# State-space layers of a decoder trunk: the order of VectorE's work beside the z projection, and which unit does which decode step

## The chip, the cores and the metric

The kernel runs on one core of a Trainium2 chip. The metric is the device time of one execution, in microseconds. A core has five engines with queues of their own: TensorE (PE), VectorE (DVE), ScalarE (ACT), GpSimd (POOL) and SyncE (SP, which only issues DMAs here). They work side by side and meet at semaphores. SBUF is the memory on the chip; PSUM has eight banks (`bank[0]` to `bank[7]`) into which TensorE writes.

## The reference

One inference step of a trunk of four layers, for a prompt of 256 tokens and for 8 decode sequences of one token with the same weights: layers 0 and 3 are Mamba-2 state-space layers, layer 1 is sparse attention, layer 2 is HGRN2, and each is followed by a mixture of experts. The change is in the state-space layers, whose mixer is, cut to what matters:

```python
proj = u @ w_in                       # columns: z (2048), xbc (3072), dt (32)
xbc = silu(causal_dwconv(xbc))        # xs (2048), B and C (4 groups of 128 each)
dt = softplus(dt_raw + dt_bias); a = -exp(a_log)
# prompt, in 2 chunks of 128 tokens, for each group of 8 heads
y_diag = (C B^T * decay) @ (xs * dt)
states = B^T @ (decay_end * xs * dt)
y_off  = (C @ h_prev) * exp(acum)
# decode, for each of 8 sequences: h = h * exp(dt a) + (dt xs) B;  y = sum(h * C)
y = y_diag + y_off + xs * d_skip
out = rmsnorm(y * silu(z), norm_g) @ w_out
```

## The kernel before

Everything is in fp32 and laid out with channels on the partitions: a tile is 128 channels by 264 tokens (256 of the prompt, 8 of decode). `ssd_layer` (line 510) holds a state-space layer. One block of code for each engine (SP line 615, GpSimd 687, TensorE 739, ScalarE 924, VectorE 1084) spells out that engine's order by hand; the engines meet at counting semaphores, which `x.at(k)` names by how often they have been raised. An engine does its list strictly in order.

**First part: the xBC projection.** TensorE makes 25 tiles (`tile(0)` to `tile(24)`, line 742: dt, then 24 tiles of B, C and x), each of 8 matmuls, into banks 0 to 2 in turn. A tile may start when the one three before it has been taken out of its bank. For each, ScalarE's `conv(p)` (line 926) and VectorE's `conv(p)` (line 1088) do the convolution. Between them, six of the 16 decode steps are done, one at each p of `IN_X` (14, 16, ..., 24).

**Second part: the z projection.** TensorE makes 16 tiles more, in `UNITS` = 8 units of two; unit u belongs to chunk u % 2 and head group u // 2 of the prompt. In unit u TensorE does, in this order (lines 896 to 906): the first tile; `turn_x(u+1)`, four transposes of x for the next unit into bank 3; `sums` in units 4 and 6; `states(u)`; `inter(u//2)` in odd units; the second tile; and `rows(u)`, 16 matmuls of y_diag into bank 4 (line 844). Then come the output projection `out(t)` (line 857) and the end of the norm.

Who must wait for whom around the change:

- `turn_x(u+1)` needs `weigh(u)` (VectorE, line 1134: x of unit u out of bank 3, multiplied by two weights), since it writes the same bank. `weigh(u+1)` needs `turn_x(u+1)`.
- `rows(u)` needs `attend(u)` (VectorE, line 1147: the decay matrix times C B^T, 128 x 1024 in place) and, since it writes bank 4, `take_rows(u-1)` (VectorE, line 1164: y_diag of the unit before is added out of bank 4). `attend(u)` needs ScalarE's `decay(u)` (line 966).
- `step(i)` (VectorE, line 1115) is one decode step for 128 channels: 8 operations of 128 x 128 on state i, then `sum_y(i-1)` (line 1129, the reduction of the step before). It needs state i in SBUF and multiplied by its decay, which is ScalarE's `scale(i)` (line 951). GpSimd's `read_state(i)` (line 694) then multiplies state i by C, and `sum_y(i)` needs that.
- SP's `store_state(i)` (line 623) writes state i out after its step and then has `load_state(i+3)` fetch a later one: four states are in SBUF at a time (`HB` = 4). SP also sends the weights (`W.send`), `load_group(3)` after store 7, and, in odd units, `load_start(u//2+2)` (line 629), which waits for `y_linked`: for group 2 until `gate(0)` has added the decode part.
- `gate(g)` (VectorE, line 1178) multiplies y by silu(z); ScalarE's `gain(g)` (line 998) follows it, and `out(0)` needs `gain(3)` for its last four matmuls.
- ScalarE in unit u (lines 1048 to 1068): the copy of the first z tile out of its bank (line 949); `load_decay`; in even units from 2 on `zed_out` (line 994, a Silu, with a load of ScalarE's table of functions ahead of it), in odd ones from 3 on `gain`; then the scales of this unit; `keep_state` in even units; the copy of the second z tile; `skip(u)`; and `decay(u+2)` and `decay(u+3)` in even units. One scale, `scale(6)`, comes ahead of unit 0, so the scales of unit u begin one step after the one with which VectorE's unit u begins.

How many decode steps a unit does is the table `IN_Z` (line 522), which VectorE, ScalarE, GpSimd and SP all go by: 2 in units 0 and 1, 1 in the others. VectorE's unit u before (lines 1234 to 1247) is: `weigh(u+1)`, `take_rows(u-1)`, `attend(u+1)`, in odd units `end_state`, then the steps, then `gate` in even units. `attend(0)` stands ahead of unit 0, after all of the first part. Steps 6 and 7 are in unit 0, 8 and 9 in unit 1, 10 in unit 2, and so on to 15 in unit 7.

Of the kernel before, what the change touches and what calls it, by code (L numbers as in the profile page):

```python
# [509 lines left out]
def ssd_layer(env, count, j, layer):  # L510
# [7 lines left out]
    UNITS = 2 * NG  # L518
    XBC, ZED = 1, 1 + NCH
    ABUF = 4  # L520
    IN_X = (14, 16, 18, 20, 22, 24)
    IN_Z = (2, 2, 1, 1, 1, 1, 1, 1)
    first = W.used
    n = f"s{j}_"

# [43 lines left out]
    with ExitStack() as st:  # L569
# [43 lines left out]
        with core.block() as block:  # L613
            @block.sync
            def _(sp):
# [51 lines left out]
                for u in range(UNITS):  # L667
                    for _ in range(IN_Z[u]):
                        store_state(i)
# [414 lines left out]
            def _(dve):  # L1084
# [3 lines left out]
                def conv(p):  # L1088

                    c = channel(p)  # L1090
                    o, ps = xbc[:, c], bank[p % 3]
                    dve.wait_ge(*conv_begun.at(p))
                    for k in (2, 1, 0):
                        s = 3 - k
                        ins = nc.vector.scalar_tensor_tensor(out=o[:, s:LP], in0=ps[:, 0:LP - s], scalar=par("conv_w", (j * NCH + c) * 4 + k),  # L1095
                                                             in1=o[:, s:LP], op0=ALU.mult, op1=ALU.add)
                        if k:
                            ins.then_inc(*y_summed.one())
                            dve.wait_ge(*y_summed.now())
                    ins.then_inc(*tile_taken.one())  # L1100
# [46 lines left out]
                def attend(u):  # L1147

                    g = u // 2
                    dve.wait_ge(*decayed.at(u + 1))  # L1150
                    nc.vector.tensor_tensor(acb[:, u % ABUF], acb[:, u % ABUF],
                                            cb[:, u % 2, 128 * g:128 * g + 128].rearrange("p (o l) -> p o l", o=1).to_broadcast([128, 8, 128]),
                                            ALU.mult).then_inc(*att_done.one())
# [61 lines left out]
                dve.wait_ge(*dt_act.at(5))  # L1215
                nc.vector.tensor_tensor(stack[32:64, :], s1[:, 0:LP], dtT[:, 0:LP], ALU.mult).then_inc(*stack_done.one())
                for p in range(3, ZED):
                    conv(p)
                    if p % 4 == 0:
                        conv_dec(p // 4 - 1)  # L1220
                    if p == 9:
                        dve.wait_ge(*conv_silu.at(2))
                        nc.vector.tensor_copy(bcp.rearrange("p (k b) -> p k b", k=8), xbc[:, CI:NCH, LP:T]).then_inc(*bc_packed.one())
                    if p == IN_X[0]:
                        dve.wait_ge(*nat_copied.at(1))
                        dve.wait_ge(*ac_sent.at(1))
                        dve.wait_ge(*e1_sent.at(1))
                    if p in IN_X:
                        step(IN_X.index(p))
                    if p == 22:  # L1230
                        weigh(0)
                attend(0)
                i = len(IN_X)
                for u in range(UNITS):
                    if u + 1 < UNITS:
                        weigh(u + 1)
                    if u >= 1:
                        take_rows(u - 1)
                    if u + 1 < UNITS:
                        attend(u + 1)  # L1240
                    if u % 2:
                        end_state(u // 2)
                    for _ in range(IN_Z[u]):
                        step(i)
                        i += 1
                    if u % 2 == 0 and u:
                        gate(u // 2 - 1)
                sum_y(CI - 1)
# [2509 lines left out]
```

## Time and profile before

| | us |
|---|---|
| median of 3 runs | 1976.16 |
| lowest, highest | 1972.54, 1976.35 |
| span of the profiled execution (first to last instruction) | 1970.9 |
| TensorE busy in the span | 1898.9 |
| VectorE, ScalarE, GpSimd busy | 842.2, 632.7, 120.6 |

The profiled execution is one more execution of the same program; its own time outside the profiler is not recorded, and its span lies 5.3 us below the median of the three runs. In the trace, a line of the timeline is a run of like instructions of one engine: the start in us, the time from the first start to the last end, the engine, the line of the code, the operation, and what it writes and reads (`late`, a memory for weights, holds most of the arrays of this stage: states, decay matrices, weighed x); "[2.75 <-DVE late L1151]" says that the engine sat idle for 2.75 us before it and what released it. Instructions of one engine overlap a little at their ends, so that the next starts about 0.1 us (on TensorE 0.17 us) before the one ahead is over. PEclk is the granted clock of TensorE as a share of 2.4 GHz; 0.5 is 1.2 GHz.

### The profile page before, as it was taken

Reading aid. Unit: us, or ns where it says so; the run is one execution under the profiler, and the core shown is the slowest. Engines: PE = TensorE matmul, PEld = TensorE weight load, DVE = VectorE, ACT = ScalarE, POOL = GpSimd, SP = SyncE. Lnnn points to the kernel's source line nnn. Section 1 sums busy time; section 2 is a strip of 40 time slices with the busy share of each in tenths; the row PEclk is TensorE's granted clock in tenths of the full one; section 3 lists DMA queues with packets and bytes.
Section 4 is the critical chain, followed back from the end, with each engine's and each line's share of the span. In section 5 each row is a group of like instructions: output and inputs, shape, how many; then the busy total and the mean of one; then the engine's idle time right before and its main releaser. Section 6 shows DMA issues by size and latency. Waiting matters only on the chain. (4 is left out here: it accounts for less than half of the span.)

```text
span 1970.9 us, 28426 instructions
## 1 busy us (share of the span) xinstructions
PE 1898.9 (96%) x11011; PEld 1187.7 (60%) x11011; DVE 842.2 (43%) x2016; ACT 632.7 (32%) x1480; POOL 120.6 (6%) x100
## 2 busy tenths in 40 slices
PE   9999999999999887899999999999999999999998
PEld 7877764444778555654445887644437877764343
DVE  4699243332112338343332363333314699242332
ACT  3489121112112216321112334211113489221111
POOL 0233000000100000000000000000000233000000
PEclk9999999999999868999999999999999999999999
DMA  9888959999837887679999468599997788959998
GB/s 331 254 300 256 366 214 421 420 420 399 276 112 247 288 257 291 235 282 420 422 421 358 148 214 335 219 421 420 421 412 243 241 301 256 363 201 421 421 421 329
DMA packets 243169, 629.67 MB, mean 319 GB/s; under 512 B 14185, under 2 KB 169113, under 8 KB 193353
## 3 DMA queue, kind: packets, MB, share of 16 engines
q1 hardware_dynamic: 231176, 613.88, 82.9%
q0 software_dynamic: 2368, 8.48, 1.4%
q10 hardware_dynamic: 9472, 5.28, 0.9%
q8 instruction: 96, 1.57, 0.3%
q14 instruction: 57, 0.46, 0.1%
HBM read 600.39 MB, written 35.56 MB: 323 GB/s over the span
## 5 line engine op out<-in xcount | busy, mean ns | idle before, releaser
L760 PE MATMUL bank<-uT,ring 128*128 128x264 f32 x1280 | 300.8, 394 | 3.6 <-DVE s_xbc L1095 3.5
L760 PEld LDWEIGHTS bank<-uT,ring 128*128 128x128 f32 x1280 | 244.7, 194 | 53.0 <-issue 7.6
L1785 PE MATMUL bank<-late,e_room 128*64 128x512 f32 x1216 | 267.1, 594 | 0.1
L1785 PEld LDWEIGHTS bank<-late,e_room 128*64 128x64 f32 x1216 | 85.8, 137 | 170.7 <-issue 167.8
L1623 DVE TENSOR_TENSOR e_room<-e_room,bank 128x512 f32<-128x512 f32 x32 | 22.0, 687 | 366.4 <-PE bank L1785 366.4
L1785 PE MATMUL bank<-ring,e_room 128*64 128x512 f32 x768 | 169.3, 593 | 0.0
L1829 PE MATMUL bank<-late,e_room 128*64 128x512 f32 x640 | 143.5, 596 | 5.8 <-DMA late<-in_moe_w 3.0
L1958 ACT ACTIVATE e_room<-bank 128x512 f32<-128x512 f32 x32 | 19.1, 597 | 319.3 <-PE bank L1785 319.3
L857 PE MATMUL bank<-s_xbc,ring 128*128 128x264 f32 x512 | 116.4, 388 | 3.8 <-ACT s_xbc L1002 3.8
L1785 PEld LDWEIGHTS bank<-ring,e_room 128*64 128x64 f32 x768 | 54.5, 137 | 108.3 <-issue 108.3
L1636 DVE TENSOR_TENSOR xT<-xT,bank 128x512 f32<-128x512 f32 x112 | 69.4, 682 | 112.9 <-PE bank L1857 112.9
L3214 PE MATMUL bank<-uT,ring 128*128 128x264 f32 x512 | 117.2, 388 | 0.0
L857 PEld LDWEIGHTS bank<-s_xbc,ring 128*128 128x128 f32 x512 | 96.6, 190 | 23.3 <-ACT s_xbc L1002 4.6
L3214 PEld LDWEIGHTS bank<-uT,ring 128*128 128x128 f32 x512 | 96.1, 190 | 17.5 <-issue 1.0
L1095 DVE SCALAR_TENSOR_TENSOR s_xbc<-bank,params,s_xbc 128x255 f32<-128x255 f32 x144 | 69.1, 481 | 71.7 <-ACT s_xbc L935 68.2
L1829 PEld LDWEIGHTS bank<-late,e_room 128*64 128x64 f32 x640 | 42.6, 136 | 89.7 <-issue 63.3
L1972 ACT ACTIVATE e_room<-bank,e_room 128x512 f32<-128x512 f32 x56 | 38.5, 687 | 158.6 <-PE bank L1829 156.5
L703 POOL TENSOR_TENSOR late<-late 128x1024 f32<-128x1024 f32 x32 | 75.6, 2362 | 168.4 <-DVE late L1124 168.4
L1829 PE MATMUL bank<-ring,e_room 128*64 128x512 f32 x384 | 85.5, 594 | 0.0
L958 ACT ACTIVATE late<-late,s_ddb 128x128 f32<-128x128 f32 x256 | 77.6, 390 | 7.2 <-DMA late<-in_ssm 7.2
L1124 DVE SCALAR_TENSOR_TENSOR late<-late,s_dtb 128x128 f32<-128x128 f32 x256 | 75.5, 366 | 0.3
L2467 PE MATMUL bank<-uT,ring 128*128 128x264 f32 x320 | 74.7, 390 | 0.0
(552 smaller groups left out, 2544.0 us busy)
## 6 DMA issues: line engine op xcount, KB each, us to landing
late<-in_moe_w SPq DMA_DIRECT2D x232, 1024.0 KB, 18.3
ring<-in_moe_w SPq DMA_DIRECT2D x144, 1024.0 KB, 15.1
ring<-in_m_w_in SPq DMA_DIRECT2D x40, 1024.0 KB, 8.7
late<-in_ssm SPq DMA_DIRECT2D x32, 512.0 KB, 6.8
out_ssm_s<-late SPq DMA_DIRECT2D x32, 512.0 KB, 4.1
ring<-in_m_w_out SPq DMA_DIRECT2D x16, 1024.0 KB, 9.0
late<-in_cache_cmp SPq DMA_DIRECT2D x64, 256.0 KB, 4.6
ring<-in_h_w_in SPq DMA_DIRECT2D x16, 1024.0 KB, 6.5
```

The source lines that it names most:

```text
L703: nc.gpsimd.tensor_tensor(tmp[:, i % 2], hbuf[:, i % HB], cg[:, g % 2], ALU.mult).then_inc(*h_read.one())
L760: mm = nc.tensor.matmul(bank[p % 3][:, 0:T], W.view(s, KT, 256)[:, k, c:c + 128], uT[:, k], start=(k == 0), stop=(k == KT - 1))
L857: mm = nc.tensor.matmul(bank[t % 4][:, 0:T], W.view(s, CI, 128)[:, k], xbc[:, k], start=(k == 0), stop=(k == CI - 1))
L958: a = nc.scalar.activation(h, h, ACT.Copy, scale=ddb[:, i, NB + b:NB + b + 1])
L1095: ins = nc.vector.scalar_tensor_tensor(out=o[:, s:LP], in0=ps[:, 0:LP - s], scalar=par("conv_w", (j * NCH + c) * 4 + k), in1=o[:, s:LP], o ...
L1124: add = nc.vector.scalar_tensor_tensor(out=h, in0=bg[:, g % 2, b], scalar=dtb[:, i, b:b + 1], in1=h, op0=ALU.mult, op1=ALU.add)
L1636: nc.vector.tensor_tensor(xT[:, 2 * i:2 * i + 2, 0:LP], xT[:, 2 * i:2 * i + 2, 0:LP], bank[b][:].rearrange("p (c t) -> p c t", c=2), ALU.a ...
L1785: mm = nc.tensor.matmul(bank[b][CAP * j:CAP * j + CAP, :], xg[:, EK // 2 * h + k, CAP * j:CAP * j + CAP], rows_of(p, key)[:, k], start=(h ...
L1829: mm = nc.tensor.matmul(bank[Y[c]][CAP * j:CAP * j + CAP, :], hT[:, f, CAP * j:CAP * j + CAP], rows_of(p, key)[:, f % 2, 512 * c:512 * c + ...
L1972: nc.scalar.activation(yg[:, half], bank[Y[c]][:], ACT.Copy, scale=weight_in(1)).then_inc(*yg_ready.one())
L2467: mm = nc.tensor.matmul(bank[t % 4][:, 0:T], W.view(s, KT, 256)[:, k, c:c + 128], uT[:, k], start=(k == 0), stop=(k == KT - 1))
L3214: mm = nc.tensor.matmul(bank[p % 3][:, 0:T], W.view(s, KT, 256)[:, k, c:c + 128], uT[:, k], start=(k == 0), stop=(k == KT - 1))
```

## The change

The table of steps becomes 1, 1, 2, 1, 2, 1, 2, 0, so that step 6 is in unit 0, 7 in unit 1, 8 and 9 in unit 2, 10 in unit 3, 11 and 12 in unit 4, 13 in unit 5, 14 and 15 in unit 6, and none in unit 7. As the table is shared, ScalarE's scales, GpSimd's reads, and SP's stores and loads move with it: ScalarE now does scale 7 in unit 0, 8 in unit 1, 9 and 10 in unit 2, 11 in unit 3, 12 and 13 in unit 4, 14 in unit 5 and 15 in unit 6. On VectorE, a unit begins with its first step; where it has a second one, `attend(u+1)` comes ahead of that and `take_rows(u-1)` behind it. `attend(0)` moves to just before `conv(24)`. Nothing is added to or removed from what is computed.

```diff
--- before.py
+++ after.py
@@ -519,7 +519,7 @@
     XBC, ZED = 1, 1 + NCH
     ABUF = 4
     IN_X = (14, 16, 18, 20, 22, 24)
-    IN_Z = (2, 2, 1, 1, 1, 1, 1, 1)
+    IN_Z = (1, 1, 2, 1, 2, 1, 2, 0)
     first = W.used
     n = f"s{j}_"
 
@@ -1215,6 +1215,8 @@
                 dve.wait_ge(*dt_act.at(5))
                 nc.vector.tensor_tensor(stack[32:64, :], s1[:, 0:LP], dtT[:, 0:LP], ALU.mult).then_inc(*stack_done.one())
                 for p in range(3, ZED):
+                    if p == ZED - 1:
+                        attend(0)
                     conv(p)
                     if p % 4 == 0:
                         conv_dec(p // 4 - 1)
@@ -1229,20 +1231,24 @@
                         step(IN_X.index(p))
                     if p == 22:
                         weigh(0)
-                attend(0)
                 i = len(IN_X)
                 for u in range(UNITS):
+                    if IN_Z[u] >= 1:
+                        step(i)
+                        i += 1
                     if u + 1 < UNITS:
                         weigh(u + 1)
+                    if u + 1 < UNITS and IN_Z[u] >= 2:
+                        attend(u + 1)
+                    if IN_Z[u] >= 2:
+                        step(i)
+                        i += 1
                     if u >= 1:
                         take_rows(u - 1)
-                    if u + 1 < UNITS:
+                    if u + 1 < UNITS and IN_Z[u] < 2:
                         attend(u + 1)
                     if u % 2:
                         end_state(u // 2)
-                    for _ in range(IN_Z[u]):
-                        step(i)
-                        i += 1
                     if u % 2 == 0 and u:
                         gate(u // 2 - 1)
                 sum_y(CI - 1)
```

## Rows read from the trace of the kernel before

**Rows 1.** The page, busy time of each engine.

```profile
PE 1898.9 (96%) x11011; PEld 1187.7 (60%) x11011; DVE 842.2 (43%) x2016; ACT 632.7 (32%) x1480; POOL 120.6 (6%) x100
```

**Rows 2.** TensorE's waits, whole span: who for whom, total us, times, longest.

```profile
PE bank L844 <- DVE late L1151: 5.5, 2, 2.8
...
PE bank L844 <- DVE s_xbc L1169: 4.3, 2, 2.1
...
PE bank L857 <- ACT s_xbc L1002: 3.8, 2, 1.9
```

**Rows 3.** Timeline of TensorE, layer 0: start, us, what, [idle before <- releaser].

```profile
118.72 1.15 PE L844 MATMUL bank<-late 128*64 128x128 f32 x16 [2.75 <-DVE late L1151]
...
119.80 5.41 PE L760 MATMUL bank<-uT,ring 128*128 128x264 f32 x16
...
130.90 1.09 PE L844 MATMUL bank<-late 128*64 128x128 f32 x16
...
131.92 3.83 PE L760 MATMUL bank<-uT,ring 128*128 128x264 f32 x16
...
135.58 0.60 PE L812 MATMUL bank<-consts,s_xbc 128*128 128x128 f32 x4
...
142.73 1.26 PE L844 MATMUL bank<-late 128*64 128x128 f32 x16 [2.13 <-DVE s_xbc L1169]
...
143.92 5.30 PE L760 MATMUL bank<-uT,ring 128*128 128x264 f32 x16
...
155.93 3.83 PE L760 MATMUL bank<-uT,ring 128*128 128x264 f32 x16
...
165.32 1.09 PE L844 MATMUL bank<-late 128*64 128x128 f32 x16
```

**Rows 4.** Windows: stretch, length, busy time by engine, then PEclk, DMA.

```profile
118.70:122.00 3.30, 3.28 (x21) 2.64 (x22) 3.30 (x8) 3.30 (x13) 0.00 (x0) 0.64 1.03 367
...
205.40:207.50 2.10, 2.01 (x12) 1.47 (x13) 0.00 (x0) 1.12 (x2) 0.00 (x0) 1.00 0.94 353
```

**Rows 5.** Timeline of ScalarE, layer 0.

```profile
108.31 2.45 ACT L976 ACTIVATE late<-late 128x128 f32<-128x128 f32 x8
...
144.62 2.45 ACT L958 ACTIVATE late<-late,s_ddb 128x128 f32<-128x128 f32 x8 [3.77 <-DMA late<-in_ssm]
...
162.02 0.36 ACT L949 COPY s_zT<-bank 128x264 f32<-128x264 f32 x1
...
162.40 1.28 ACT L996 ACT_TABLE_LOAD   x1
...
163.69 1.08 ACT L996 ACTIVATE s_zT<-s_zT 128x1056 f32<-128x1056 f32 x1
...
164.68 2.43 ACT L958 ACTIVATE late<-late,s_ddb 128x128 f32<-128x128 f32 x8
...
196.82 1.28 ACT L983 ACTIVATE s_xbc<-s_xbc,params 128x128 f32<-128x128 f32 x4
```

**Rows 6.** Timeline of VectorE, layer 0.

```profile
111.31 1.52 DVE L1095 SCALAR_TENSOR_TENSOR s_xbc<-bank,params,s_xbc 128x255 f32<-128x255 f32 x3 [2.32 <-ACT s_xbc L935]
...
112.97 2.19 DVE L1124 SCALAR_TENSOR_TENSOR late<-late,s_dtb 128x128 f32<-128x128 f32 x8
...
115.07 1.21 DVE L1132 TENSOR_REDUCE s_ys<-late 128x8 f32<-128x1024 f32 x1
...
116.20 2.47 DVE L1151 TENSOR_TENSOR late<-late 128x1024 f32<-128x1024 f32 x1
...
118.59 1.28 DVE L1142 TENSOR_TENSOR late<-bank,late 128x512 f32<-128x512 f32 x2
...
200.04 0.68 DVE L1169 TENSOR_TENSOR s_xbc<-s_xbc,bank 128x512 f32<-128x512 f32 x1
```

**Rows 7.** Timeline of GpSimd, layer 0.

```profile
115.23 2.35 POOL L703 TENSOR_TENSOR late<-late 128x1024 f32<-128x1024 f32 x1 [7.55 <-DVE late L1124]
```

**Rows 8.** Timeline of SP's DMA queue, layer 0.

```profile
135.71 0.39 SPq L621 DMA_DIRECT2D late<-in_ssm  x1
```

## The prediction, made before the changed kernel ran

> **What bounds the kernel now.** I read the page first: TensorE is busy for 96% of the span [rows 1], so time can only come from or go to what stops TensorE. The table of waits on TensorE comes next: three of its entries lie in the state-space stage, each twice (layers 0 and 3) and equally long both times [rows 2]: rows(0) waits 2.75 us for attend(0), rows(2) waits 2.1 us for take_rows(1), out(0) waits 1.9 us for gain(3). The timeline of TensorE in layer 0 shows what follows a wait [rows 3]. After the first, rows(0) took 1.15 us and the next tile 5.41, where the same two took 1.09 and 3.83 in unit 4: 1.64 us more. After the second they took 1.26 and 5.30: again 1.64 us. The windows say why: the granted clock is 0.64 in the stretch after the first wait (part of it at 1.2 GHz, the rest at 2.4), and 1.00 after the 1.9 us wait [rows 4]. So a wait of 2.1 us or more has so far cost 1.64 us on top, and one of 1.9 us nothing. Per layer the three cost 2.75 + 1.64 + 2.13 + 1.64 + 1.9 = 10.1 us. That is all that this change can win: some 20 us in two layers.
>
> **The change, part by part.** Times are of layer 0; layer 3 repeats them [rows 2].
>
> *attend(0) goes ahead of conv(24).* ScalarE's decay(0) ends at 108.31 + 2.45 = 110.76 [rows 5]. VectorE, which sat idle until 111.31 [rows 6], can do attend(0) there in about 1.21 us (the 2.47 us of its row are 1.38 us of standing still, until GpSimd's read from 115.23 to 117.58 ended, and 1.1 us of work [rows 6, 7]). It is done by 112.0, TensorE wants it at 118.72 - 2.75 = 115.97: the wait of 2.75 us goes, and the slow tile behind it. conv(24), step(5) and GpSimd's read move 0.62 us later. conv(24) frees a bank for a tile that starts at 117: hidden.
>
> *Unit 0 begins with step(6), and weigh(1) stands behind it.* step(5) now starts at 112.97 + 0.62 = 113.59, its sum at 115.69, and step(6) is next at 116.82. But GpSimd reads state 5 from 115.85 to 118.20, and step, like the attend of rows 6, stands still meanwhile. So step(6) runs from 118.20 for 2.10 us, sum_y(5) for 1.13, weigh(1) for 1.28 [rows 6]: done at 122.7. TensorE needs 4.68 us for rows and a tile (130.90 to 135.58 [rows 3]), so after rows(0) at 115.97 it is through tile 27 at 120.65 and wants weigh(1) for turn_x(2). **New wait: 2.1 us.** It is nearest to the 2.13 us that lowered the clock, so I add 1.64 us. If it did not lower it, little is won: unit 2 then waits for ScalarE, which is not sooner for it.
>
> *Units 2, 4 and 6 do two steps, and take_rows(u-1) stands behind the second.* This is the main term. In ScalarE's order, scale(9) comes in unit 2, behind the copy of that unit's first tile and zed_out(0); scale(12) and scale(15) stand the same way in units 4 and 6. Before, a step's scale ran a unit ahead. What this chain takes is in ScalarE's timeline, in unit 4, where nothing waits: the copy starts at 162.02, then a table load, the Silu, and the scale, which ends at 164.68 + 2.43 = 167.11 [rows 5]: 5.1 us from the filled tile. Then come the second step (2.10), its sum_y (1.13) and take_rows (0.68 [rows 6]): with the handovers 9.1 us from the filled tile until rows(u) may start. TensorE needs less: in unit 2 the first tile ends at 131.92 + 3.83 = 135.75 and rows(2) was ready at 142.73 - 2.13 = 140.60, 4.85 us later; in unit 4, with sums, 159.76 to 165.32, 5.56 us [rows 3]. **New waits: 4.25 us in unit 2, 3.55 us each in units 4 and 6, 11.35 us in all.** Each is longer than both that lowered the clock: 3 x 1.64 = 4.9 us more. The moved attend(u+1) (1.2 us) lies within the wait for the scale and costs nothing.
>
> In this chain ScalarE's table load takes 1.28 us, and the Silu starts 0.01 us after it ends [rows 5]. The Trainium skill ("ScalarE: Activation LUTs", What ACT_TABLE_LOAD costs) puts a drain of 1.38 us on top of 1.28 us. By that, each of the three waits would be 1.4 us longer and the sum 8 us higher in two layers; the row has no room for it, so it decides.
>
> *The last steps come earlier.* Before, sum_y(15) waited for GpSimd and pushed take_rows(7) to 200.04, while skip(7) had ended at 196.82 + 1.28 = 198.10 [rows 5, 6]. With step(15) in unit 6, take_rows(7) starts 1.9 us sooner after rows(7), and out(0)'s wait of 1.9 us goes.
>
> *The queues.* Count from the time at which unit 2's first tile is filled. SP's load_state(11) now stands behind load_start(2), which waits for gate(0). take_rows(1) is done at 9.1, gate(0)'s part that load_start wants some 2 us later, and two small loads, one weight tile and a store go out first: the load is issued at about 13. ScalarE reaches scale(11) at about 18.5: TensorE starts rows(2) at 9.1, unit 3's first tile 1.0 later, and fills it 3.8 + 1.64 later (15.5), and ScalarE has a copy and gain(0) to do, some 3 us. With the 8.5 us that load 11 took before (out at 135.71 + 0.39, scale at 144.62 [rows 5, 8]) the state is there at 21.7, so ScalarE waits 3 us, and scale(11) ends at 24.2, 1.7 us ahead of unit 4's first tile (15.5 + 10.4): hidden, just. load_state(14) stands behind load_start(3) in the same way. The last weight tile of z goes out behind load_start(2) too, five units before TensorE wants it; load_group(3) now follows the read of state 7, three units ahead of step(12): both hidden. GpSimd's mask(5) now follows the reads of states 8 and 9: scale(9) 5.1, step 2.1, read 2.4 [rows 7], mask about 1.1, so 10.7; ScalarE is at decay(5) only at about 13 (scale(10) 2.4, copies and skip 2, table 1.3, decay(4) 2.4); without that cover attend(5) still has all of unit 3.
>
> **The sum.** New per layer: 2.1 + 11.35 + 4 x 1.64 = 20.0 us. Old: 10.1 us. Net 9.95 us, twice: 19.9 us. On the profiled execution that is 1970.9 + 19.9 = 1990.8 us; the median of the three runs is 5.3 us above its span, so 1996. Clock, from both sides: no new wait lowers it (9.95 - 6.6 = 3.4 us a layer, 1983), or each costs it twice over (16.5 us a layer, 2009); I take once, as both rows show.
>
> **Rivals.**
> *The clock stays up* through the new waits, as through the 1.9 us one: 1983, or a few us more since unit 2's wait then grows. Against it: 2.13 and 2.75 us have lowered it, twice each. 0.10.
> *The state loads come late.* From about 8.7 us of landing time on, each further us for states 11 and 14 shows twice a layer. At 11 us: 4 x 2.3 = 9 us more, 2005. For it: 8.5 us has been seen; against it: SP sends nothing in the unit and a half before that load's turn. 0.10.
> *Faster: the second scale is not late.* Were scale(9), (12) and (15) done when VectorE wants them, the chain would be turn_x, weigh, attend, step, sum and take_rows: 0.45 + 1.20 + 1.13 + 3.23 + 0.68 + 0.1 = 6.8 us from the filled tile, waits of 1.95, 1.25 and 1.25 us with the clock up, and 2.1 + 1.64 + 4.45 = 8.2 us against 10.1: 1.9 us a layer won, 1972. It decides at a scale that ends 3.4 us after the tile; the row says 5.1, and ScalarE takes its work in order. 0.04.
> *The order does not matter*, because TensorE would be held elsewhere anyway: the page and the waits show nothing that would take the place. 0.02.
>
> **How the numbers follow.** The forecast has 0.74: 1996. The range 1986 to 2005 leaves out most of the case with the clock up, the faster case and the far end of the late loads. A measurement of this kernel can tell 0.2%, about 4 us, from no change. Faster by more than that needs all of the faster rival and a little luck: 0.03; within it: 0.04; slower: 0.93.
>
> **What would show it.** In the profile of the changed kernel TensorE's waits at rows have no entry for attend(0); they have three in each layer of 3.5 to 4.5 us for take_rows, and turn_x(2) one of about 2 us for weigh(1); out(0)'s is gone. VectorE idles ahead of steps 9, 12 and 15 for ScalarE's scale. The clock row shows about eight short stretches at 1.2 GHz in the two stages instead of four. If VectorE does not wait ahead of those steps, the main term is wrong; if scale(11) waits so long that step(11) holds up unit 4, the loads were underrated.

## The result, and the profile after

The changed kernel takes 2001.3 us (median of 4 runs, 1997.05 to 2004.22) where the kernel before took 1976.26 (4 runs, 1972.54 to 1981.32). The ratio of the compared runs is 1.0152, with a 95% interval of 1.0122 to 1.0182: slower. That ratio is above the one of the two medians, 1.0127, and what makes the difference is not on record; by it the loss is 30 us, and the 1976.16 us on which the forecast stood become 2006, just above its range. The forecast was 1996, with a range from 1986 to 2005: the side was right, and the loss was underrated, at 19.9 us where the medians lie 25 apart and the ratio gives 30.

The runs of one kernel lie up to 20 us apart (17 later runs of the kernel before: 1957.97 to 1977.45), and much of that comes from between the two state-space layers: a stretch that no edit here touches took 1266.8 us in one profiled execution (e1) and 1282.8 in another (e6). So the finer measure here is the **stage**: in each state-space layer the stretch from the first matmul of `tile(0)` (line 757) to the one that sums the squares for the norm (line 871). For layer 3 the windows here and in the table below begin at the last matmul of that tile, 3.0 us after its first, in every kernel alike, so differences between kernels hold. The windows of both kernels show it for layers 0 and 3; columns as in [rows 4]. The kernel before:

```profile
12.40:215.30 202.90, 195.86 (x1053) 158.17 (x1053) 146.86 (x310) 130.94 (x355) 52.17 (x33) 0.98 0.90 291
1489.20:1694.20 205.00, 194.90 (x1038) 158.64 (x1037) 144.15 (x303) 129.84 (x353) 52.99 (x33) 0.98 0.82 262
```

The changed kernel:

```profile
12.40:229.60 217.20, 201.19 (x1053) 162.46 (x1053) 143.32 (x310) 131.93 (x355) 53.25 (x33) 0.94 0.84 274
1503.40:1721.30 217.90, 198.77 (x1040) 161.10 (x1038) 140.54 (x303) 130.74 (x353) 53.43 (x33) 0.95 0.77 250
```

The stages grew by 14.3 and 12.9 us, 27.2 together, where the whole span grew by 26.8 (1970.9 to 1997.7). What lies between them, 1489.20 - 215.30 = 1273.9 us, is 1273.8 after. All of the loss is in the two stages. TensorE is busy 5.3 and 3.9 us longer in them, for the same matmuls: that is the clock, and the rest is waits. Over the whole span it is busy only 4.9 us longer than in [rows 1], for the same 11011 instructions, since the stretch between the stages took 3.5 us less of its time:

```profile
PE 1903.8 (95%) x11011; PEld 1190.0 (60%) x11011; DVE 835.0 (42%) x2016; ACT 634.7 (32%) x1480; POOL 122.1 (6%) x100
```

In the table of waits rows(u) has waited 28.1 us for take_rows(u-1), where [rows 2] had 4.3:

```profile
PE bank L844 <- DVE s_xbc L1169: 28.1, 8, 6.5
```

The entries for attend(0) and for out(0) are gone. TensorE's timeline of layer 0 shows the waits one by one, with the tile behind each, as [rows 3] did:

```profile
122.10 0.63 PE L812 MATMUL bank<-consts,s_xbc 128*128 128x128 f32 x4 [1.92 <-DVE late L1142]
...
128.32 1.09 PE L844 MATMUL bank<-late 128*64 128x128 f32 x16 [0.28 <-DVE s_xbc L1169]
...
144.52 1.98 PE L844 MATMUL bank<-late 128*64 128x128 f32 x16 [6.49 <-DVE s_xbc L1169]
146.42 5.97 PE L760 MATMUL bank<-uT,ring 128*128 128x264 f32 x16
...
172.28 1.97 PE L844 MATMUL bank<-late 128*64 128x128 f32 x16 [3.71 <-DVE s_xbc L1169]
174.18 5.75 PE L760 MATMUL bank<-uT,ring 128*128 128x264 f32 x16
...
199.70 1.97 PE L844 MATMUL bank<-late 128*64 128x128 f32 x16 [3.60 <-DVE s_xbc L1169]
201.60 5.69 PE L760 MATMUL bank<-uT,ring 128*128 128x264 f32 x16
```

Turn_x(2), rows(1), rows(2), rows(4) and rows(6) wait 1.92 + 0.28 + 6.49 + 3.71 + 3.60 = 16.0 us (layer 3: 1.91 + 0.27 + 6.40 + 3.71 + 3.61 = 15.9), against 6.8 before. The three long ones are each followed by a slow rows(u) and a slow tile: with the 1.09 and 3.83 us of an undisturbed pair taken off, 3.0, 2.8 and 2.7 us, 8.6 in all, against 3.3 before. So layer 0 loses 9.2 in waits and 5.3 to the clock, 14.5 of the 14.3 measured. In layer 3 the same pairs cost 6.75 us (2.2, 1.7 and 2.9): 9.1 + 3.5 = 12.6 of 12.9. The windows show the clock: full behind the 1.9 us wait, 0.60 behind the long one, so four fifths of that stretch were granted 1.2 GHz.

```profile
122.00:128.00 6.00, 5.90 (x30) 4.62 (x30) 6.00 (x13) 5.94 (x18) 2.43 (x2) 1.00 1.06 393
144.50:152.30 7.80, 7.78 (x33) 6.27 (x34) 6.83 (x14) 4.51 (x16) 4.59 (x4) 0.60 0.45 121
```

What rows(2) waits for is read on the other three engines. ScalarE, from the filled tile of unit 2 at 133.17 on (the last line is scale(11), in unit 3):

```profile
133.21 0.38 ACT L949 COPY s_zT<-bank 128x264 f32<-128x264 f32 x1 [0.26 <-PE bank L760]
...
133.61 1.28 ACT L996 ACT_TABLE_LOAD   x1
134.91 1.08 ACT L996 ACTIVATE s_zT<-s_zT 128x1056 f32<-128x1056 f32 x1
135.90 4.76 ACT L958 ACTIVATE late<-late,s_ddb 128x128 f32<-128x128 f32 x16
...
157.63 2.45 ACT L958 ACTIVATE late<-late,s_ddb 128x128 f32<-128x128 f32 x8 [1.93 <-DMA late<-in_ssm]
```

VectorE (step(8), then from 138.36 on step(9), its sum_y and take_rows(1)):

```profile
131.64 2.19 DVE L1124 SCALAR_TENSOR_TENSOR late<-late,s_dtb 128x128 f32<-128x128 f32 x8 [0.91 <-ACT late L958]
...
138.36 4.29 DVE L1124 SCALAR_TENSOR_TENSOR late<-late,s_dtb 128x128 f32<-128x128 f32 x8 [1.07 <-ACT late L958]
142.57 1.21 DVE L1132 TENSOR_REDUCE s_ys<-late 128x8 f32<-128x1024 f32 x1
143.70 0.68 DVE L1169 TENSOR_TENSOR s_xbc<-s_xbc,bank 128x512 f32<-128x512 f32 x1
```

GpSimd (mask(4), then the read of state 8):

```profile
137.43 1.09 POOL L692 TENSOR_SCALAR_AFFINE_SELECT late<-late 128x1024 f32<-128x1024 f32 x1 [9.74 <-DMA late<-scr_ac]
138.49 2.43 POOL L703 TENSOR_TENSOR late<-late 128x1024 f32<-128x1024 f32 x1
```

ScalarE's two scales are one line of 16; the first eight end half way, at 138.3, 5.1 us after the filled tile, as forecast. Step(9) starts there and takes 4.29 us, not 2.18: step(8) had been over at 133.8, but GpSimd did not read state 8 then, since mask(4), queued ahead of that read, waited 9.74 us for decay data. The read ran from 138.49 to 140.92, right beside step(9), which was done only at 142.65.

### The profile page after: what moved, and what is told of

The parts are those of the page before. It is cut to its first block and busy times, and to the rows that moved or that the text cites. A ratio compares the mean times of both kernels' runs of the same rounds, so it can differ in the third digit from the quotient of the medians.

```text
span 1997.7 us, 28426 instructions
## 1 busy us (share of the span) xinstructions
PE 1903.8 (95%) x11011; PEld 1190.0 (60%) x11011; DVE 835.0 (42%) x2016; ACT 634.7 (32%) x1480; POOL 122.1 (6%) x100
## 5 line engine op out<-in xcount | busy, mean ns | idle before, releaser
L760 PE MATMUL bank<-uT,ring 128*128 128x264 f32 x1280 | 306.7, 399 | 3.2 <-DVE s_xbc L1095 3.2
L760 PEld LDWEIGHTS bank<-uT,ring 128*128 128x128 f32 x1280 | 249.1, 197 | 54.4 <-issue 7.7
L3220 PE MATMUL bank<-uT,ring 128*128 128x264 f32 x512 | 117.2, 388 | 0.0
L3220 PEld LDWEIGHTS bank<-uT,ring 128*128 128x128 f32 x512 | 96.1, 190 | 17.5 <-issue 1.0
L2473 PE MATMUL bank<-uT,ring 128*128 128x264 f32 x320 | 74.7, 390 | 0.0
```

The source lines that it names most:

```text
L760: mm = nc.tensor.matmul(bank[p % 3][:, 0:T], W.view(s, KT, 256)[:, k, c:c + 128], uT[:, k], start=(k == 0), stop=(k == KT - 1))
L2473: mm = nc.tensor.matmul(bank[t % 4][:, 0:T], W.view(s, KT, 256)[:, k, c:c + 128], uT[:, k], start=(k == 0), stop=(k == KT - 1))
L3220: mm = nc.tensor.matmul(bank[p % 3][:, 0:T], W.view(s, KT, 256)[:, k, c:c + 128], uT[:, k], start=(k == 0), stop=(k == KT - 1))
```

## The experiments

"Stages" are layers 0 and 3 of the profiled execution, "over" their sum over the 407.9 us of the kernel before. The stages come from one execution each, and the clock alone makes them differ: in the changed kernel the same waits cost 8.6 us in one layer and 6.75 in the other. So a difference of 2 us in a stage can be the clock. Below the first row ratios are against runs of the kernel before on the same chip (medians 1971.92, 1971.12 and 1972.73 us); three kernels ran once and have no ratio.

| experiment | time, us | ratio, 95% interval | stages, us | over |
|---|---|---|---|---|
| the change | 2001.3 | 1.0152, 1.0122 to 1.0182 | 217.2, 217.9 | 27.2 |
| e6, the table alone | 1998.54 | 1.0147, 1.0111 to 1.0183 | 217.6, 220.3 | 30.0 |
| e5, the order alone | 1984.13 | 1.0069, 1.0035 to 1.0104 | 207.2, 210.4 | 9.7 |
| e4, attend(0) alone | 1971.13 | 1.0003, 0.998 to 1.0027 | 200.3, 203.7 | -3.9 |
| e3, mask(4) behind read 8 | 1998.33 | - | 214.2, 217.1 | 23.4 |
| e2, second scale ahead | 1992.34 | - | 211.9, 213.5 | 17.5 |
| e8, e2 and e3 | 1989.39 | 1.0082, 1.0058 to 1.0106 | 208.5, 212.3 | 12.9 |
| e1, take_rows first | 1988.48 | 1.0106, 1.0063 to 1.0149 | 211.9, 212.1 | 16.1 |
| e12, e1, e2 and e3 | 1980.48 | 1.0038, 1.0015 to 1.0061 | 207.7, 210.3 | 10.1 |
| e11, e1 with half steps | 1974.55 | - | 205.5, 208.1 | 5.7 |
| e7, before, attend(0), keep_state | 1973.76 | 1.0008, 0.9986 to 1.003 | 204.3, 204.3 | 0.7 |
| e10, before, spread | 1962.98 | 0.9946, 0.9922 to 0.9971 | 197.2, 198.2 | -12.5 |

### Which part: the table, the order, attend(0)

**e6, the table alone**, in the kernel before:

```diff
-    IN_Z = (2, 2, 1, 1, 1, 1, 1, 1)
+    IN_Z = (1, 1, 2, 1, 2, 1, 2, 0)
```

> The kernel before with the new table of steps (1, 1, 2, 1, 2, 1, 2, 0) and nothing else: attend(0) and the order of each unit stay. Theory 'scale' (a second step in units 2, 4 and 6 waits for a scale that stands behind zed_out, and what is behind that step on VectorE is late): here the second step stands last in its unit, so the waits come one unit later, at rows(3), rows(5) and rows(7), 3 to 4 us each, beside the old 2.75 us at rows(0); the stage is 9 to 12 us longer than before, the kernel 18 to 24 us slower than before. Rival 'order' (the cost is take_rows behind the second step): without the new order those waits are under 1.5 us each and the kernel is at most 6 us slower than before.

It costs as much as the whole change, and the time came as expected, but not for the reason given: no second step waited for its scale here. Step(8), step(9) and gate(0) now lie in one unit, and VectorE works from 135.4 to 158.8 us without a break, with step(9) at 3.39 us beside GpSimd's read; rows(3) waits for that. With the old order take_rows stands ahead of the steps, so the waits are others. In TensorE's timeline, layer 0, the lines are rows(0), rows(3), rows(4), states(5), rows(5), rows(6) and rows(7); in layer 3 states(5) waits 4.65 us:

```profile
117.82 1.09 PE L844 MATMUL bank<-late 128*64 128x128 f32 x16 [2.75 <-DVE late L1151]
...
153.23 1.98 PE L844 MATMUL bank<-late 128*64 128x128 f32 x16 [2.96 <-DVE s_xbc L1169]
...
168.83 1.09 PE L844 MATMUL bank<-late 128*64 128x128 f32 x16 [3.62 <-DVE s_xbc L1169]
...
177.51 1.10 PE L825 MATMUL bank<-late 128*128 128x512 f32 x2 [1.70 <-ACT s_s L991]
...
184.72 1.09 PE L844 MATMUL bank<-late 128*64 128x128 f32 x16 [1.66 <-DVE s_xbc L1169]
...
197.25 1.90 PE L844 MATMUL bank<-late 128*64 128x128 f32 x16 [2.04 <-DVE s_xbc L1169]
...
210.83 1.09 PE L844 MATMUL bank<-late 128*64 128x128 f32 x16 [1.79 <-DVE s_xbc L1169]
```

Behind the longest stands a state load. ScalarE's scale(11) waited 8.39 us for it, skip(3) stands behind that scale, and take_rows(3) needs skip(3):

```profile
164.09 0.99 ACT L958 ACTIVATE late<-late,s_ddb 128x128 f32<-128x128 f32 x3 [8.39 <-DMA late<-in_ssm]
```

So the rival "the state loads come late" is real with this table; the load took 11.4 us from its issue (152.72) to that scale, 8.1 in the changed kernel (149.57 to 157.63), where scale(11) waited 1.93 us and no wait of TensorE's followed from it.

**e5, the order alone**: the changed kernel with the old table.

```diff
-    IN_Z = (1, 1, 2, 1, 2, 1, 2, 0)
+    IN_Z = (2, 2, 1, 1, 1, 1, 1, 1)
```

> The changed kernel with the old table of steps (2, 2, 1, 1, 1, 1, 1, 1): the new order alone. Theory (take_rows behind the second step costs in whatever unit has two): units 2, 4 and 6 are free of waits, and the price moves to unit 1, which has steps 8 and 9: one wait of 6 to 9 us at rows(1), beside turn_x(2)'s 1.9 us; out(0)'s 1.9 us may stay. The stage is 3 to 6 us longer than before, the kernel some 6 to 12 us slower than before. Rival (the table is what costs, the order is harmless): no wait over 2 us at any rows, and the stage is 4 us a layer shorter than before, since rows(0)'s wait is gone.

The long wait moved to a unit with two steps, rows(1), and stood there alone, 7.15 us in layer 0 and 5.91 in layer 3; turn_x(2) kept its 1.9, states(1) waited 0.85 and 1.62. Out(0)'s wait stayed away: it goes with the order (no step behind the last take_rows) as well as with the table.

```profile
138.19 1.97 PE L844 MATMUL bank<-late 128*64 128x128 f32 x16 [7.15 <-DVE s_xbc L1169]
```

The rival expected here, that the order is harmless, does not hold. The table alone costs 30.0 us, the order alone 9.7 and both 27.2. The two do not add: where a unit has two steps, each arrangement puts one wait or another on TensorE.

**e4, attend(0) alone**, ahead of conv(24), in the kernel before:

```diff
                 for p in range(3, ZED):
+                    if p == ZED - 1:
+                        attend(0)
                     conv(p)
...
-                attend(0)
                 i = len(IN_X)
```

> The kernel before with attend(0) moved ahead of conv(24), nothing else. Theory 'free' : rows(0)'s wait of 2.75 us and the 1.64 us behind it go, rows(2) stays: 4.4 us a layer, about 1967 us. Rival 'next in line': TensorE, 4.4 us sooner, reaches states(1) at about 121.2 and meets keep_state(0), which ScalarE does behind two scales and ended at 124.0: a new wait of about 2.8 us at states(1) in place of the 2.75, with the clock lowered as before; 0 to 1.5 us a layer is won, 1973 to 1976 us.

The wait of rows(0) went, as the forecast said of this part, and most of it came back within one unit (the stages are 2.6 and 1.3 us shorter, the time is the same). In TensorE's timeline states(1) now waits 2.96 us (4.13 in layer 3) for keep_state(0):

```profile
123.90 1.64 PE L825 MATMUL bank<-late 128*128 128x512 f32 x2 [2.96 <-ACT s_s L991]
```

In ScalarE's, keep_state(0) (line 991) stands behind the two scales of unit 0:

```profile
118.52 4.77 ACT L958 ACTIVATE late<-late,s_ddb 128x128 f32<-128x128 f32 x16
123.19 0.57 ACT L991 COPY s_s<-bank 128x512 f32<-128x512 f32 x1
```

**e7, keep_state ahead of the scales**, on top of e4:

```diff
+                    if u % 2 == 0:
+                        keep_state(u // 2)
                     for _ in range(IN_Z[u]):
                         if i < CI:
                             scale(i)
                         i += 1
-                    if u % 2 == 0:
-                        keep_state(u // 2)
```

> The kernel before with attend(0) ahead of conv(24), and ScalarE's keep_state ahead of the scales of its unit; old table, old order. Theory 'VectorE is full': the wait of 3 to 4 us that attend(0) alone left at states(1) goes, but TensorE then meets VectorE's work of units 0 and 1 (four steps) at rows(1), rows(2) and rows(3), 5 us together; the stage is 1 to 4 us a layer shorter than before, the kernel 2 to 8 us faster. Rival 'one late copy' (keep_state was all that held TensorE there): no wait over 1 us is left but out(0)'s 1.9, the stage is 7 to 8 us a layer shorter, the kernel 15 us faster than before.

The wait at states(1) went too, and the next came: rows(1) 2.39 us in both layers, rows(2) 3.01 and 3.35, for take_rows. The wait of 2.39 us cost nothing on top, in either layer, though the one of 2.13 in [rows 3] had cost 1.64: rows(1) and the tile behind it took their undisturbed 1.09 and 3.83 us.

```profile
128.96 1.09 PE L844 MATMUL bank<-late 128*64 128x128 f32 x16 [2.39 <-DVE s_xbc L1169]
129.99 3.83 PE L760 MATMUL bank<-uT,ring 128*128 128x264 f32 x16
```

Nothing was won (1.0008). Two steps in unit 0 and two in unit 1 fill VectorE (from 110.86 to 150 us it idles 0.5), and whatever TensorE gains at rows(0) it waits for one unit later. Of the gain that was expected here, none showed.

### What is in the wait of rows(2)

**e3, mask(4) behind the read of state 8**, in the changed kernel:

```diff
-                    for _ in range(IN_Z[u]):
+                    for k in range(IN_Z[u]):
                         read_state(i)
                         i += 1
-                    if u >= 1 and u + ABUF - 1 < UNITS:
+                        if u == 2 and k == 0:
+                            mask(ABUF)
+                    if u >= 2 and u + ABUF - 1 < UNITS:
```

> The changed kernel with GpSimd's mask(4) moved behind its read of state 8, nothing else. Theory (the 2.2 us that rows(2) waits beyond the forecast are step(9) standing still while GpSimd, held up by mask(4)'s late load, reads state 8): the read goes at about 133.9, step(9) takes 2.2 us instead of 4.3, rows(2) waits 4.3 us instead of 6.5, and the stage is 2 us a layer shorter; rows(4) and rows(6) keep 3.7 and 3.6 us. Rival (scale(9) or the steps before are late by themselves): rows(2) keeps its 6.5 us.

In VectorE's timeline (its lines stand two further down) step(9) takes 2.25 us, with GpSimd's read of state 8 long over:

```profile
139.46 2.25 DVE L1126 SCALAR_TENSOR_TENSOR late<-late,s_dtb 128x128 f32<-128x128 f32 x8 [1.00 <-ACT late L960]
```

and in TensorE's, rows(2) waits 4.46 us (4.39 in layer 3), where the changed kernel had 6.49 and the forecast 4.25:

```profile
143.58 1.97 PE L846 MATMUL bank<-late 128*64 128x128 f32 x16 [4.46 <-DVE s_xbc L1171]
```

Rows(4) and rows(6) kept 3.71 and 3.60. So the 2 us that the forecast missed at rows(2) are GpSimd's read beside the step. The stages got 3.0 and 0.8 us shorter: in layer 3 the slow pairs behind the three waits cost more this time (7.7 us where the changed kernel had 6.75).

**e2, the second scale of a unit at the end of the unit before**, in the changed kernel:

```diff
-                    for _ in range(IN_Z[u]):
+                    for _ in range(min(IN_Z[u], 1)):
                         if i < CI:
                             scale(i)
                         i += 1
...
                     skip(u)
+                    if u + 1 < UNITS and IN_Z[u + 1] >= 2:
+                        scale(i)
+                        i += 1
```

> The changed kernel with ScalarE's scale(9), (12) and (15) moved to the end of the unit before, behind skip, so that they no longer stand behind the copy of the first z tile and zed_out. Theory (the second step waits for its scale): VectorE's idle time ahead of steps 12 and 15 goes, and the waits at rows(4) and rows(6) fall from 3.7 and 3.6 us to about 1.3; at rows(2) only from 6.5 to about 5.4, since GpSimd's mask(4) and read of state 8 hold step(9) there. Rival (the second step is late for another reason: VectorE's own work or GpSimd): all three waits stay within 0.5 us of what they were.

Partly. Rows(6) fell from 3.6 to 1.72 and 2.31 us. Rows(4) did not (3.76 and 4.95), because ScalarE now met the load of state 11 earlier and waited 3.39 us for it. Rows(2) did not either (6.63 and 6.15): step(9) no longer waited for its scale, but now GpSimd was late. VectorE's timeline, step(9) and the sum_y behind it:

```profile
136.73 2.19 DVE L1127 SCALAR_TENSOR_TENSOR late<-late,s_dtb 128x128 f32<-128x128 f32 x8
142.21 1.22 DVE L1135 TENSOR_REDUCE s_ys<-late 128x8 f32<-128x1024 f32 x1 [3.30 <-POOL late L703]
```

GpSimd's: mask(4) took 2.36 us beside the step where it took 1.09 alone, and the reads of states 8 and 9 came behind it:

```profile
137.51 2.36 POOL L692 TENSOR_SCALAR_AFFINE_SELECT late<-late 128x1024 f32<-128x1024 f32 x1 [10.30 <-DMA late<-scr_ac]
139.84 4.66 POOL L703 TENSOR_TENSOR late<-late 128x1024 f32<-128x1024 f32 x2
```

Here VectorE's step held up GpSimd; in the changed kernel it was the other way round.

**e8, both edits, of e2 and e3**, in the changed kernel.

> The changed kernel with both: the second scale at the end of the unit before, and mask(4) behind the read of state 8. Theory (scale and read together make rows(2)'s wait): rows(2) falls from 6.5 us to 2 to 3.2, rows(6) stays near 2, rows(4) at 3.5 to 5, since its scale(12) or scale(11) waits for state loads that SP sends behind gate(0); the stage is 4 to 6 us longer than before instead of 13 to 14, the kernel 8 to 13 us slower than before. Rival (something else holds step(9) or sum_y(8)): rows(2) stays over 4 us.

Rows(2) stayed at 4.12 us in both layers, without a wait for scale(9) and with the mask behind the read. VectorE's timeline says why: from step(8), which waited 0.90 us for its own scale, to take_rows(1), whose end lets rows(2) go, it does not idle. Step(8), sum, weigh, attend, step(9) (0.8 us longer than alone, beside mask(4)), sum, take_rows: 132.06 to 142.4. It is full; the scale that I made the main term was hiding a list that takes nearly as long (4.12 against e3's 4.46), of which up to 0.9 us is the wait for scale(8) and up to 0.8 the mask. At rows(6) the early scale did what it should: 1.23 us are left in both layers. Rows(4) waits 3.08 and 5.14: in layer 0 scale(11) waits 2.72 us for its state there, and step(11) 3.69 for that scale.

```profile
132.06 2.19 DVE L1129 SCALAR_TENSOR_TENSOR late<-late,s_dtb 128x128 f32<-128x128 f32 x8 [0.90 <-ACT late L960]
...
137.70 3.01 DVE L1129 SCALAR_TENSOR_TENSOR late<-late,s_dtb 128x128 f32<-128x128 f32 x8
...
141.76 0.67 DVE L1174 TENSOR_TENSOR s_xbc<-s_xbc,bank 128x512 f32<-128x512 f32 x1
```

### Take_rows off the chain

**e1, take_rows(u-1) right behind weigh(u+1)**, ahead of attend and the second step, in the changed kernel:

```diff
                     if u + 1 < UNITS:
                         weigh(u + 1)
-                    if u + 1 < UNITS and IN_Z[u] >= 2:
-                        attend(u + 1)
-                    if IN_Z[u] >= 2:
-                        step(i)
-                        i += 1
                     if u >= 1:
                         take_rows(u - 1)
-                    if u + 1 < UNITS and IN_Z[u] < 2:
+                    if u + 1 < UNITS:
                         attend(u + 1)
+                    if IN_Z[u] >= 2:
+                        step(i)
+                        i += 1
```

> The changed kernel with one thing moved: in units with two steps take_rows(u-1) stands right behind weigh(u+1), ahead of attend(u+1) and of the second step. Theory 'place' (TensorE waits because take_rows stands behind the second step): the waits at rows(2), rows(4) and rows(6), 13.8 us a layer, and the slow matmuls behind them, 7 to 8.5 us a layer, are gone and nothing takes their place; turn_x(2) keeps its 1.9 us; the stage is then some 8 us a layer shorter than before the change, and the kernel takes about 1960 us. Rival 'work' (VectorE is full: two steps do not fit beside TensorE's unit wherever they stand): the second step now ends 2 to 3 us late for the next unit, and waits of 3 to 5 us appear at rows(3) and rows(5); the kernel takes 1985 to 1992 us.

The wait of rows(2) is gone, and rows(3) waits 5.7 us in both layers, rows(4), states(5) and rows(5) another 5.2 and 5.4 together. VectorE works on without a break from 132 to 157 us, and in that stretch attend took 2.11 us and step(9) 4.28, beside GpSimd's mask and read:

```profile
138.62 2.11 DVE L1151 TENSOR_TENSOR late<-late 128x1024 f32<-128x1024 f32 x1
140.65 4.28 DVE L1124 SCALAR_TENSOR_TENSOR late<-late,s_dtb 128x128 f32<-128x128 f32 x8
```

11.1 of the 27.2 us come back, so what the place of take_rows costs is real. The wait of rows(3) is VectorE's work, late one unit further on. That of rows(4) comes from a state load: behind 157 us VectorE stands idle for 6.77 us, since ScalarE's scale(11) waits for its state:

```profile
161.52 0.99 ACT L958 ACTIVATE late<-late,s_ddb 128x128 f32<-128x128 f32 x3 [7.37 <-DMA late<-in_ssm]
```

**e11, the same with half of each step.** It leaves out the update of four of the eight decode sequences in every step, so that VectorE has 1.05 us less to do in each:

```diff
-                    for b in range(NB):
+                    for b in range(NB // 2):
```

> The kernel of e1_take_first, in which a decode step updates 4 of the 8 sequences instead of 8 (the update of the other four is left out): VectorE has 1.05 us less to do in each step, all orders and all loads stay. Theory 'work' (the 5.7 us at rows(3) in e1_take_first are VectorE's unbroken work from step(8) on): steps 8, 9 and 10 are 3 us shorter together and rows(3) waits 2.5 to 3 us; the stage is 3 to 5 us a layer shorter than in e1_take_first. Rival 'late inputs' (step(9) starts when scale(9) and GpSimd's read of state 8 allow it, whatever VectorE did before): rows(3) still waits over 4.5 us, and the stage is shorter by less than 2 us.

The stages are 10.4 us shorter than in e1, so VectorE's work is on the path. But rows(3) fell only from 5.7 to 4.1 us: step(9) still took 4.07 us for four operations, most of it standing still for GpSimd, so leaving out work of VectorE's own took little there. Scale(11) waited 7.06 us for its state here too, and states(5), 2.60 and 2.03 us, is the next wait in length.

**e12, e1, e2 and e3 together.**

> The changed kernel with take_rows ahead of the second step, the second scale at the end of the unit before, and mask(4) behind the read of state 8. Theory 'late inputs' (scale, GpSimd's mask and the place of take_rows are the whole price of the table): no wait over 1.5 us is left but turn_x(2)'s 1.9, the stage is 5 to 8 us a layer shorter than before, the kernel 10 to 16 us faster than before. Rival 'work' (two steps do not fit into VectorE's unit): waits of 2.5 to 4 us stay at rows(3) and rows(5), the stage is 1 to 5 us a layer longer than before, and the kernel 2 to 10 us slower than before.

10.1 us over the kernel before remain, 1.0038, as the rival "work" had expected (2 to 10 us slower). Waits of 1.2 to 4.0 us are left at turn_x(2) and rows(3) to rows(6). One of them, rows(4) in layer 0, 3.33 us, goes back to state 11 again. In ScalarE's timeline scale(11) waits for the load:

```profile
157.92 2.45 ACT L960 ACTIVATE late<-late,s_ddb 128x128 f32<-128x128 f32 x8 [5.85 <-DMA late<-in_ssm]
```

and in VectorE's, step(11) waits for that scale:

```profile
160.40 2.19 DVE L1129 SCALAR_TENSOR_TENSOR late<-late,s_dtb 128x128 f32<-128x128 f32 x8 [6.25 <-ACT late L960]
```

So with take_rows, the late scale and the mask out of the way the new table still loses, now in part to the load that the forecast called hidden, just. What holds the other rows was not taken apart.

### A version that beats both

**e10, VectorE's order spread.** The kernel before with its old table, keep_state ahead of the scales as in e7, and VectorE's second part as one list written out. The excerpt leaves out the loop that walks the list. Most steps are followed by something that takes its data out of PSUM (weigh, take_rows) while GpSimd reads the state, and attend(0) stands behind conv(24):

```diff
-                attend(0)
-                i = len(IN_X)
-                for u in range(UNITS):
...
+                ORDER = ("step 5", "conv 24", "attend 0", "step 6", "weigh 1", "attend 1", "step 7", "weigh 2", "end 0", "take 0", "attend 2",
+                         "step 8", "weigh 3", "step 9", "take 1", "step 10", "attend 3", "take 2", "end 1", "gate 0", "weigh 4", "attend 4",
+                         "attend 5", "step 11", "weigh 5", "take 3", "gate 1", "step 12", "weigh 6", "take 4", "step 13", "end 2", "attend 6",
+                         "attend 7", "step 14", "take 5", "weigh 7", "gate 2", "step 15", "take 6", "end 3")
```

> The kernel before with its old table, keep_state ahead of the scales, and VectorE's second part written out as one list in which nearly every step is followed by a weigh or a take_rows (which read PSUM and do not stand still for GpSimd's read), step(5) and attend(0) stand around conv(24), and gates follow a take_rows. Theory 'standing still' (part of what fills VectorE is waiting for GpSimd's reads, and an order without that leaves room): rows(0)'s wait goes, at rows(1) and rows(2) 1 to 3 us stay together, out(0)'s 1.9 goes; the stage is 4 to 7 us shorter than before in each layer and the kernel 8 to 14 us faster than before. Rival 'VectorE is full' (the work itself is too much whatever the order): waits of 5 us in all turn up at other rows or turn_x, the kernel is within 4 us of before.

1962.98 us, 0.5% faster than the kernel before (0.9922 to 0.9971). Its windows, both stages, have the clock at 1.00 and 0.99:

```profile
11.80:209.00 197.20, 192.74 (x1052) 155.94 (x1052) 141.69 (x310) 130.92 (x355) 53.08 (x33) 1.00 0.94 303
1486.30:1684.50 198.20, 191.67 (x1040) 155.92 (x1038) 139.09 (x303) 129.99 (x353) 52.96 (x33) 0.99 0.85 274
```

What waits are left in TensorE's timeline of layer 0 are turn_x(2) with 0.17 us, and rows(1), rows(2) and rows(6):

```profile
128.34 1.09 PE L844 MATMUL bank<-late 128*64 128x128 f32 x16 [1.67 <-DVE s_xbc L1169]
...
138.96 1.09 PE L844 MATMUL bank<-late 128*64 128x128 f32 x16 [0.91 <-DVE s_xbc L1169]
...
181.91 1.09 PE L844 MATMUL bank<-late 128*64 128x128 f32 x16 [0.98 <-DVE s_xbc L1169]
```

That is 3.7 us of waits instead of 6.8, and no slow tile behind any of them instead of two of 1.64: together 6.3 us, where the stage of layer 0 is 5.7 shorter. VectorE was busy for 141.7 us of that stage where it was 146.9 before, with the same instructions: 5.2 us less of standing still. Which of the list's places bring how much was not tried one by one.

## Where the prediction was right, and which step failed

The loss came out larger than forecast because two terms of the sum were too small: the wait of rows(2), in which the second step was put at 2.10 us and took 4.29, and the clock behind the long waits. And for rows(2) the reason given, the late scale, turned out to be only one of two that cost nearly the same.

- **Direction and place: right.** All of the loss is in the two stages, at the waits that it named, for the instructions that it named: turn_x(2) for weigh(1), rows(2), (4) and (6) for take_rows. The waits of rows(0) and out(0) are gone, as it said.
- **"New waits: 4.25 us in unit 2, 3.55 us each in units 4 and 6": right for two of three.** Rows(4) and rows(6) measured 3.71 and 3.60 (the scale 5.1 us after the filled tile, as worked out). Rows(2) measured 6.49 and 6.40: **this term failed, by 2.2 us a layer.** The step behind it is "then come the second step (2.10)". I had followed GpSimd's queue for mask(5), and had step(6) stand still beside a read in unit 0, but did not ask where the read of state 8 goes when the table moves it from unit 1 to unit 2, behind mask(4). It went right beside step(9); e3 takes it away and leaves 4.46.
- **"Then come the second step": the late scale as the cause is shown for rows(6), hardly for rows(2).** With the scale early and the mask behind the read (e8), rows(6) falls from 3.60 to 1.23 us, but rows(2) only from 4.46 to 4.12. The forecast followed ScalarE's chain and put only the second step and what follows it on VectorE; in the trace VectorE is busy with step(8), its sum, weigh(3) and attend(3) until 137.3 and waits only 1.07 us for scale(9). At rows(4) the state loads come in as soon as the scale does not hold it, so what it owes to the scale stays open.
- **"Each is longer than both that lowered the clock: 3 x 1.64": failed, by 2.0 us in layer 0 and 0.2 in layer 3.** The 1.64 us were taken as the price of one fall of the clock. After the long waits the same pair of instructions cost 1.7 to 3.0 us more, and the 1.9 us at turn_x(2), for which I also added 1.64, cost nothing. Per layer 8.6 and 6.75 instead of 6.6: that layer 3 comes so close is luck, four prices of 2.2, 1.7, 2.9 and 0 us in place of four of 1.64.
- **The sum.** Waits 2.5 us a layer over the forecast's 13.45, clock 2.2 us over in both layers together: 2 x 2.5 + 2.2 = 7.2, which is the difference between 27.2 and 19.9 but for 0.1.
- **Turn_x(2), 2.1 us: right** (1.92, 1.91). **attend(0): right** for its own wait; e4 shows that alone most of it would have been given back at states(1), which the forecast did not say.
- **The state loads: hidden, as forecast, but not by a margin of their own.** Scale(11) waited 1.93 us for its state, against the 3 worked out, and scale(14) 3.42, and no wait of TensorE followed from either. In e6, e1, e12 and e2 scale(11) waits 8.39, 7.37, 5.85 and 3.39 us, and rows(4) stands behind it: the load takes 11.4, 10.3, 9.9 and 9.2 us from issue to use there, 8.1 in the changed kernel; the forecast had it show from about 8.7 on.
- **The rivals.** The clock did not stay up. The faster case, a second scale that is not late, would not have come true with an early scale either: e2 and e8 give it one, and rows(2) still waits 6.6 and 4.1 us. Its sum of 6.8 us took a step next to GpSimd at its lone duration and let VectorE start on time; in unit 6, where both hold, its 1.25 us are met by 1.23 (e8). That the order does not matter is ruled out by e5, whose stages are 9.7 us longer.
- **The table load.** It took 1.28 us and the Silu began 0.02 us after its end (133.61 to 134.91). The Trainium skill ("ScalarE: Activation LUTs", What ACT_TABLE_LOAD costs) adds a drain of 1.38 us; the trace after shows none either.

## What to carry to other kernels

A table that several engines share moves work in every queue that reads it: follow each moved item to its neighbours on each engine, and ask which of them run at the same time on engines that make each other stand still. A wait taken from the critical engine is worth something only if the engine that it waited for has room; where that engine has no idle time for several units (e7, e1), the wait came back one or two units later, and what won here was a list with less standing still (e10). And price a wait together with the clock behind it, as a range and not as one figure: here rows paid nothing on top of waits of 1.2 to 1.8 us, and from nothing to 3 us on top of longer ones.

## What the runs showed of the hardware that was not expected

**VectorE and GpSimd stop each other, in both directions.** Beside GpSimd's read the eight operations of step(9) took 4.29 us instead of 2.18; beside its mask and read attend took 2.11 instead of 1.22 (e1); beside step(9) GpSimd's mask took 2.36 instead of 1.09 (e2). Take_rows, which has one input in PSUM, kept its 0.68 us beside a read of state 9 (142.72 to 145.08). The Trainium skill ("SBUF — State Buffer", Who interferes with whom) has a VectorE instruction with two SBUF inputs and a GpSimd instruction that reads SBUF contend, and not one with at most one SBUF input (outside VectorE's two-port modes); the trace agrees in both.

**The clock's price does not follow from the length of the wait.** In layer 0 and layer 3 of the changed kernel waits of 3.6 to 6.5 us were followed by 1.7 to 3.0 us of extra time, without order between the two (3.71 us cost 2.8 in one layer and 1.7 in the other). Over all kernels the waits of rows tell this: eleven of 1.23 to 1.72 us, with a tile behind, cost nothing; those of 2.04 to 7.15 us cost 1.4 to 3.1, but for six that cost nothing: 2.39 us twice (e7), 2.31 (e2), 2.90 (e1), and 2.95 and 3.74 (e6), all with the granted clock at 1.00 behind them. So the forecast's reading, that a wait of 2.1 us or more lowers the clock, held in the kernel before and not in general. Waits of 1.9 us at turn_x(2), with no other wait close behind, came twelve times in the runs (six kernels, two layers) and were free eleven times; in layer 0 of e12 the eight matmul records of `inter` (line 832 before; two records for each matmul of the code) took 1.92 us instead of 1.05 and the tile behind them 4.52 instead of 3.73. Out(0), which also waits 1.9 us, was free in the kernel before [rows 4] and cost 1.7 us in layer 0 of e7: its last eight records took 3.74 us instead of 2.05, at a granted clock of 0.55, where the same place in layer 3 had 1.00. What decides that was not settled.
